# Sample vectors gathered by three loads, last convolution rows transposed on chip, first supertile reordered

## The edit

Three things. First, the sample's vectors lie in DRAM in two arrays with the states' layout, d_gl (128 x 352) and d_sm (128 x 258): the stores are split by half head or by group, some are repeated for each head, and three loads replace the 33 of before. Second, the last three columns of xbc_raw are copied to a buffer of their own by GpSimd, transposed on TensorE in the epilogue and stored as rows; the memset of Pm waits for that copy. The loads of the GLA states of the sample get steps of their own, three of the four at the end of supertile 6. Third, the order of the first supertile: casts and the first two x projections come earlier, the casts of units 5 to 10 too, and the loads of the gates' first halves are issued in the prologue.

```diff
 def prologue():
+    na, nb = normalise(1)
-    out += [("zxn",), ("alr", 0), ("dt", 0), ("wa", 0), ("wcast", 0), ("wcast", 1), ("softplus", 0), ("dtexp", 0), ("rates", 0), ("la", 0), ("scan", 0),
-            ("zxnT",), ("zxnTs",), ("eb", 0), ("ebl", 0)]
+    out += [("wcast", 0), ("wcast", 2), ("zxn",), ("alr", 0), ("dt", 0), ("wa", 0), ("softplus", 0), ("dtexp", 0), ("rates", 0), ("la", 0), ("scan", 0)]
+    out += [("wcast", 1), ("x", 0, 0), ("xraw", 0, 0), ("x", 0, 1), ("xraw", 0, 1), ("eb", 0), ("ebl", 0), ("zxnT",), ("zxnTs",)]
     for cc in range(2):
         out += [("k", 0, cc), ("ktT", 0, cc)]
     for cc in range(2):
         out += [("q", 0, cc), ("qtT", 0, cc)]
-    out += [("wcast", 2), ("x", 0, 0), ("xraw", 0, 0), ("x", 0, 1), ("xraw", 0, 1), ("conv", 0, 0), ("wcast", 3), ("x", 0, 2), ("xraw", 0, 2), ("conv", 0, 1),
-            ("x", 0, 3), ("xraw", 0, 3), ("conv", 0, 2)]
...
+    out += [("wcast", 3), ("wcast", 4)] + na[:2] + nb[:2] + na[2:4]
+    for cc in range(2, 6):
+        out += [("x", 0, cc), ("xraw", 0, cc), ("conv", 0, cc - 2)]
+    out += nb[2:4] + [("conv", 0, 4), ("conv", 0, 5), ("wcast", 5), ("wcast", 6)]
+    out += [("gates",), ("zp", "a"), ("zp", "dt"), ("zdta",), ("zp", "qk"), ("ze", "qk"), ("wcast", 7), ("wcast", 8)]
+    for cc in range(6):
+        out += [("xsil", 0, cc)]
+    return out + [("halo", 0)] + nb[4:]
...
 def first_slot(s):
-    out += at7(("zld",), ("zc",), ("zQ", 0), ("zQ", 1))
+    out += at7(("zld",), ("zldS", 2), ("zc",), ("zQ", 0), ("zQ", 1))
...
+    out += at0(("wcast", 9), ("wcast", 10), ("late",))
...
 def second_slot(s):
+    if s == NSC - 2:
+        out += [("zldS", 0), ("zldS", 1), ("zldS", 3)]
...
             def hT():
...
+                q.wait_ge("halo_ok", NSC)
+                for i, ccs in enumerate((range(4), range(4, 6))):
+                    b = SHORT["cv%d" % i]
+                    claim(b, ("z_dve", at(Z_DVE, "cv%d" % i)))
+                    for cc in ccs:
+                        ins = eng.transpose(bank[b][0:3, (cc % 4) * 128:(cc % 4 + 1) * 128], last[:, cc, :], ident_f[:, :])
+                    done(ins)
...
+                pe_done("cv0")
+                q.wait_ge("h_ok", 2 * NT)
+                done(eng.tensor_copy(out=cst[0], in_=bank[SHORT["cv0"]][0:3, :]))
+                pe_done("cv1")
+                q.wait_ge("xw_ok", NT)
+                q.wait_ge("y_ps", NT)
+                done(eng.tensor_copy(out=cst[1], in_=bank[SHORT["cv1"]][0:3, 0:256]))
...
             def consts():
-                q.wait_ge("out_conv", 48)
+                q.wait_ge("halo_ok", NSC)
                 done(eng.memset(Pm, 0.0))
...
             def halo(s):
                 q.wait_ge("conv_ok", 18 * (s + 1))
-                eng.tensor_copy(out=xbc_raw[:, :, 0:3], in_=xbc_raw[:, :, SC:SC + 3]).then_inc(S["halo_ok"], 1)
+                eng.tensor_copy(out=last[:, :, :] if s == NSC - 1 else xbc_raw[:, :, 0:3], in_=xbc_raw[:, :, SC:SC + 3]).then_inc(S["halo_ok"], 1)
...
             def load():
                 q.wait_ge("halo_ok", NSC)
-                for r in range(3):
-                    eng.dma_start(out=convp[r, :].rearrange("(c p) -> p c", p=128), in_=xbc_raw[:, :, r], allow_slow_non_contiguous=True).then_inc(S["out_conv"], 16)
-                q.wait_ge("xn_ok", NT)
...
-                q.wait_ge("out_conv", 48)
...
+                for name, n in (("z_qk_st", 64), ("z_a_st", 32), ("z_v_st", 32), ("z_g_st", 16), ("z_z_st", 32), ("z_xc_st", 160), ("z_dt_st", 64)):
+                    q.wait_ge(name, n)
+                eng.dma_start(out=fx[:, 0:224], in_=d_gl[:, 0:224]).then_inc(S["z_gl"], 16)
+                eng.dma_start(out=g3, in_=d_gl[0:64, 224:352]).then_inc(S["z_g3"], 16)
+                eng.dma_start(out=fx[:, 352:610], in_=d_sm).then_inc(S["z_s2"], 16)
```

More of the change, by code:

```diff
@@ L65, in z_signals @@
     return {
-        "hT": {"pe": ["hT"], "dve": ["hT"]},
+        "hT": {"pe": ["hT", "cv0", "cv1"], "dve": ["hT", "cv0", "cv1"]},
         "zsq": {"act": ["sq"]}, "zxn": {"pool": ["rs0", "rs1", "xn"]}, "zxnT": {"pe": ["xnT"]}, "zxnTs": {"dve": ["xnT"]},
@@ L170, in first_slot @@
     out += [("ccol", *c)] + rms + norm
-    out += at0(("za",), ("zdAe",), ("wcast", 5), ("wcast", 6))
+    out += at0(("za",), ("zdAe",))
     out += [("v", *c), ("vtok", *c), ("ecum", *c, 0), ("diff", *c, 0), ("ecum", *c, 1), ("diff", *c, 1)]
+    out += at0(("wcast", 9), ("wcast", 10), ("late",))
     out += nx(("x", n, 0), ("xraw", n, 0))
@@ L179, in first_slot @@
     out += nx(("x", n, 2), ("xraw", n, 2), ("q", n, 0), ("q", n, 1), ("qtT", n, 0), ("qtT", n, 1))
-    out += at0(("zp", "x0"), ("ze", "x0"), ("zp", "x1"), ("ze", "x1"), ("wcast", 7), ("wcast", 8))
+    out += at0(("zp", "x0"), ("ze", "x0"), ("zp", "x1"), ("ze", "x1"))
     out += [("mul", *c)]
@@ L186, in first_slot @@
     out += [("o", *c), ("osq", *c), ("t1", *c)]
-    out += at0(("wcast", 9), ("wcast", 10), ("late",), ("zbuf",), ("zbufT",), ("zu",))
+    out += at0(("zbuf",), ("zbufT",), ("zu",))
     out += merge_steps(p, 0)[1:]
@@ L316 @@
         turns = 3
-    if step[0] in ("alr", "wa", "dt", "k", "q", "x", "g", "z", "v", "cum", "xtok", "gt", "ab", "hT", "zp", "zalrT", "zwa", "zbuf", "zu", "zgss"):
+    if step[0] == "hT":
+        parts = ["hT", "cv0", "cv1"]
+    elif step[0] in ("alr", "wa", "dt", "k", "q", "x", "g", "z", "v", "cum", "xtok", "gt", "ab", "zp", "zalrT", "zwa", "zbuf", "zu", "zgss"):
         parts = [step]
@@ L362, in dscr @@
         return nc.dram_tensor(n, shape, F32, kind="Internal").ap()
[L364 to L368, removed]
+    d_gl = dscr("d_gl", [128, 352])
+    d_sm = dscr("d_sm", [128, 258])
     with ExitStack() as st:
@@ L456, in build_program @@
         hout = tmp4[0:64, :, :].rearrange("p a b -> p (a b)").rearrange("p (h n) -> p h n", h=8)
+        cst = [rs[0:3, :, :].rearrange("p a b -> p (a b)"), scrB[0:3, 0:512].bitcast(F32)]
+        last = sb("last", [128, 6, 3], F32)
         xnTs = sb("xnTs", [128, 8, NS], BF16)
@@ L825, in hT @@
             def hT():
-                b = SHORT[("hT",)]
+                b = SHORT["hT"]
                 claim(b, ("z_dve", at(Z_DVE, "hT")))
@@ L1126, in tanh_step @@
                 q.wait_ge("z_g_st", 16)
-                q.wait_ge("z_z_st", 16)
+                q.wait_ge("z_z_st", 32)
                 act(th[m % 2][:, :, :], v4(bank[b][:, :], 2), AF.Tanh, "tg_ok", scale=0.5)
@@ L1170, in evict @@
                     if n == "g":
-                        q.wait_ge("z_qk_st", 32)
+                        q.wait_ge("z_qk_st", 64)
                     if n == "z":
-                        q.wait_ge("z_v_st", 16)
+                        q.wait_ge("z_v_st", 32)
                     act(stgt[0 if n in ("qk", "g") else 1], src[0:NS, :], AF.Identity)
@@ L1209, in kv_z @@
             def kv_z(h):
-                q.wait_ge("z_gl", 128)
+                q.wait_ge("z_gl", 16)
                 if h == 0:
@@ L1229, in g3_z @@
                 act(g3, g3, AF.Silu)
-                q.wait_ge("z_s2", 384)
+                q.wait_ge("z_s2", 16)
                 act(z2, z2, AF.Silu)
@@ L1446, in tgm_step @@
                 q.wait_ge("mrg_ok", 8 * s + m)
-                q.wait_ge("z_xc_st", 48)
+                q.wait_ge("z_xc_st", 160)
                 stt(tg[:, :, :], th[m % 2][:, :, :], 1.0, v4(bank[SHORT[("ab", s, m)]][:, :], 2), ALU.add, ALU.mult, "tgm_ok")
@@ L1503, in hT @@
                 done(eng.tensor_copy(out=hout.rearrange("p (g hh) n -> p hh g n", g=2),
-                                     in_=bank[SHORT[("hT",)]][0:64, :].rearrange("p (hh g n) -> p hh g n", hh=4, g=2)))
+                                     in_=bank[SHORT["hT"]][0:64, :].rearrange("p (hh g n) -> p hh g n", hh=4, g=2)))
+                pe_done("cv0")
[5 more added lines that the diff above has]
+                done(eng.tensor_copy(out=cst[1], in_=bank[SHORT["cv1"]][0:3, 0:256]))
             def xnTs_z():
@@ L1684, in fin, with first_gates, late_weights @@
                 eng.dma_start(out=yp[t * 128:(t + 1) * 128, :], in_=xr[ti][:]).then_inc(S["yst%d" % ti], 16)
-            def late_weights():
-                n = len(W_UNITS)
-                q.wait_ge("wcast_v", n // 2 - 1)
+            def first_gates():
                 for n in ("ga0", "gb0"):
                     eng.dma_start(out=w_block(w_in_bf, n), in_=w_block(w_in, n)).then_inc(S["w_" + n], 16)
+            def late_weights():
                 q.wait_ge("wcast_v", (len(W_UNITS) + 1) // 2)
@@ L1724, in pool_program @@
                 eng.dma_start(out=w_block(w_in_bf, n), in_=w_block(w_in, n)).then_inc(S["w_" + n], 16)
-            run_steps({"xn": xn_step, "ebl": ebl_step, "halo": halo, "mrg": mrg_step, "fsq": fsq, "fin": fin, "late": late_weights, "fold": fold,
+            run_steps({"xn": xn_step, "ebl": ebl_step, "halo": halo, "mrg": mrg_step, "fsq": fsq, "fin": fin, "gates": first_gates, "late": late_weights, "fold": fold,
                        **pool_sample(eng, q)})
@@ L1800, in xres @@
```

(68 more changed lines are left out.)

## The program it belongs to

```python
hn = rmsnorm(x, norm_g); proj = hn @ w_in
q, k, v, g, a_lr, z, xbc, dt_raw, gate_a, gate_b = split(proj)
o, S_new = gla_recurrence(q, k, v, log_a, S0)            # S: 4 heads x 64 x 128
o = rmsnorm(o) * silu(g)
xbc_c, buf_new = causal_conv(xbc, buf, conv_w, conv_b)   # buf_new: last 3 rows x 768
y, h_new = ssd_recurrence(xs, dt, A, B, C, h0)           # h: 8 heads x 64 x 64
y = rmsnorm((y + d_skip * xs) * silu(z))
merged = sigmoid(gate_a) * (o @ w_br_gla) + sigmoid(gate_b) * (y @ w_br_ssd)
return rmsnorm(x + merged @ w_out), S_new, h_new, buf_new
```

## Where the time went without the edit

| | before |
|---|---|
| time, median of 3 | 745.9 us (744.25 to 754.77) |
| the profiled execution: its own time, span of its slowest core | 749.1 us, 747.5 us |
| TensorE matmul busy | 580.9 us (78%) |
| VectorE busy | 432.5 us (58%) |
| ScalarE busy | 360.5 us (48%) |
| GpSimd busy | 146.0 us (20%) |
| DMA traffic | 18779 packets, 56.31 MB, 7200 packets under 512 B |
| share of the chain that ended last | PE 56%, DVE 14%, issue 12%, ACT 11%, DMA 5% |

### Profiler output for the unedited kernel

One profiled execution on the slowest core, in us unless ns is written; L12 is line 12 of the kernel. 1 busy time (PEld: TensorE's weight loads), 2 busy tenths in 40 slices (PEclk: granted clock), 3 DMA queues, 4 the chain that ended last, 5 costly groups with the idle time before them and its releaser, 6 DMA issues.

```text
span 747.5 us, 14791 instructions; the slowest of 8 cores (735.4 to 747.5 us)
## 1 busy us (share of the span) xinstructions
PE 580.9 (78%) x4758; PEld 424.1 (57%) x4758; DVE 432.5 (58%) x911; ACT 360.5 (48%) x731; POOL 146.0 (20%) x229
## 2 busy tenths in 40 slices
PE   1656856979988997998899789988995048947892
PEld 1434644668557865875686568566854037715631
DVE  2453354576676575657475857576663056688433
ACT  2456445654764557364636564665364024633220
POOL 4020011223211230122023102310300012324211
PEclk9977867999999998999899989999998569977997
DMA  8970789500130022003100300030006862445101
GB/s 249 344 243 1 121 133 175 152 1 2 57 114 1 2 88 82 2 1 114 58 1 20 123 31 1 2 112 3 1 1 101 28 109 62 112 113 153 29 29 39
DMA packets 18779, 56.31 MB, mean 75 GB/s; under 512 B 7200, under 2 KB 7760, under 8 KB 16272
## 3 DMA queue, kind: packets, MB, share of 16 engines
q1 hardware_dynamic: 14784, 38.49, 19.9%
q0 software_dynamic: 3776, 16.84, 9.9%
q10 hardware_dynamic: 144, 0.04, 0.1%
HBM read 50.63 MB, written 13.26 MB: 85 GB/s over the span
## 4 chain that ended last, share of the span: by engine, by line
PE 56%; DVE 14%; issue 12%; ACT 11%; DMA 5%; POOL 1%; DVEq 1%; ACTq 0%; SPq 0%; POOLq 0%
PE pb L769 14%; PE pb L556 11%; PE pb L792 8%; PE pb L781 7%; DMA convp<-xbc_raw 4%; PE pb L657 3%; PE pb L633 3%; PE pb L819 2%; DVE xr L1268 2%; DVE cacc L1268 2%; DVE xsT L1268 1%; PE pb L908 1%; ACT L978 1%; DVE y L1268 1%; ACT eb L978 1%
## 5 line engine op out<-in xcount | busy, mean ns | idle before, releaser
L556 PE MATMUL pb<-xnT,w_in_bf 128*128 128x256 bf16 (+1 forms) x1216 | 167.2, 291 | 44.4 <-ACT xsT L978 15.4
L556 PEld LDWEIGHTS pb<-xnT,w_in_bf 128*128 128x128 bf16 (+1 forms) x1216 | 119.0, 103 | 80.7 <-issue 55.0
L769 PE MATMUL pb<-xnT,w_in_bf 128*128 128x256 bf16 x1024 | 125.3, 277 | 0.8 <-DVE tmp L1503 0.7
L769 PEld LDWEIGHTS pb<-xnT,w_in_bf 128*128 128x128 bf16 x1024 | 100.3, 99 | 16.5 <-issue 2.4
L1673 POOL TENSOR_TENSOR mrgT<-tg 128x256 bf16<-128x256 f32 x64 | 51.2, 800 | 188.5 <-DVE tg L1268 186.4
L978 ACT ACTIVATE th<-pb 128x512 f32<-128x512 f32 x64 | 38.1, 595 | 84.1 <-PE pb L769 84.0
L1268 DVE SCALAR_TENSOR_TENSOR tg<-th,pb 128x512 f32<-128x512 f32 x64 | 43.8, 684 | 51.7 <-PE pb L781 39.8
L792 PE MATMUL pb<-wout,mrgT 128*128 128x512 bf16 x256 | 59.6, 387 | 0.5 <-POOL mrgT L1673 0.5
L1268 DVE SCALAR_TENSOR_TENSOR xsT<-xbc_raw,par,xsT 128x256 f32<-128x256 f32 x96 | 52.4, 545 | 11.5 <-ACT xsT L978 4.0
L978 ACT ACT_TABLE_LOAD x35 | 44.9, 1283 | 13.0 <-DMA xt<-xp 7.6
L978 ACT ACTIVATE xbc_raw<-pb 128x256 f32<-128x256 f32 x48 | 18.4, 384 | 59.4 <-PE pb L556 59.1
(11 more groups left out here) (231 smaller groups left out, 949.6 us busy)
## 6 DMA issues: line engine op xcount, KB each, us to landing
xt<-xp SPq DMA_DIRECT2D x16, 512.0 KB, 5.0
xr<-xp SPq DMA_DIRECT2D x16, 512.0 KB, 3.8
yp<-xr POOLq DMA_DIRECT2D x16, 512.0 KB, 3.0
wout<-w_units SPq DMA_DIRECT2D x4, 1024.0 KB, 13.4
w_in_bf<-w_in POOLq DMA_DIRECT2D x4, 1024.0 KB, 19.8
w_in_bf<-w_units SPq DMA_DIRECT2D x3, 1024.0 KB, 16.9
wbrg<-w_units SPq DMA_DIRECT2D x2, 1024.0 KB, 13.1
wbrs<-w_units SPq DMA_DIRECT2D x2, 1024.0 KB, 13.2
```

Source lines behind the costliest of these rows:

```text
L556: ins = eng.matmul(bank[b][0:m, 0:SC], lhsT=w_cols(name, kc, c0, m), rhs=xnT[s % 3][:, kc, :], start=kc == 0, stop=kc == 7)
L769: ins = eng.matmul(bv[:, j, :], lhsT=w_cols(gate, kc, (m % 4) * 128, 128), rhs=xnT[s % 3][:, kc, :], start=kc == 0, stop=kc == 7)
```

## A guess before measuring

The prediction took one transfer, the stores of convp that VectorE's memset awaits, as the bound, not an engine. It summed 745.9 - 32 - 4 + 2 = 711.9, rounded down to 711 us, range 701 to 720.

## On the chip

Change in run time: -4.4%.

The changed kernel takes 716.1 us (median of 4 runs, 715.73 to 716.46); the kernel before took 749.3 us beside it (median of 4, 744.25 to 754.77). The ratio is 0.9555, 95% interval 0.9475 to 0.9636: faster by 4.4%.

What follows compares the result with a forecast made beforehand.

Steps and rivals of the forecast that it cites:

- The stall: First slot of the last supertile: memset of Pm no longer waits for convp's stores, taking TensorE's gap, 32 us, off the path.
- The way back to no gain: Merged sample loads come as late as the old, state updates stall instead of the memset, near 742 us; within 2%: 0.03.
- The reading that the split stores of the sample cost nothing: Merged loads and split stores of the sample cost queue time on SyncE that nobody waits for.
- The epilogue: Stores return as six fp32 transposes, 2.6 us, plus two small VectorE copies; some hides, so 2 us are added.
- The first supertile: At the start, TensorE waits 12.5 us for weight casts; earlier casts and x projections save a third, 4 us.
- The clock: Work without the gap should keep more of TensorE's clock; the sum of 711.9 is rounded down to 711 us.
- the start of the sum: The time of the kernel before, from which the forecast's terms are counted: 745.9 us.

## Review

### Why the prediction was right, and where its terms were off

The main cause of the measured gain is that three element-wise stores of 3 KB each, issued ahead of the sample's loads, left the way. Before, VectorE stood 34.3 us at a memset of the buffer that they read, until the last had landed, on the slowest core (20.3 to 34.3 over the cores), and TensorE 32.2 us behind it; after, 0.5 and 0.3 us. The second cause is the new order of the first supertile. The time was forecast as 711 us, in a range of 701 to 720, and came out as 716.1.

**The stall, forecast as -32 us.** Right in place and nearly in size: -33.8 us of wait on the slowest core, of which 3.3 us returned as work that had been hidden under the wait, so -30.5 us. The forecast counted TensorE's gap and not VectorE's, because VectorE would still wait for TensorE's cumulative sum; it does not, but it waits 1.86 and 1.03 us for ScalarE there. What the forecast did not see is that the stores cost time even where nobody waits for them. With the stores left at their place but no wait for them, and no transposes, the kernel took 724.0 to 732.5 us (the kernel before 751.3 beside it): the loads behind them landed after 28.4 us instead of 4.1, and TensorE stood 26.6 us for the state update. With the same stores issued behind the loads the loads landed after 3.7 us, and the kernel took 711.6 to 722.3 us (the kernel before 758.5 beside it). The Trainium skill, DMA: Bandwidth & Descriptors, section Queues, rings and completion order, says that each DMA engine consumes the descriptors of a ring in order; the trace agrees, with 28.4 us for a load behind the stores and 3.7 us for it ahead of them. One part stays untested. In the kernel before, the program issued the sample's loads only when the stores had landed, and the eight loads of the GLA state were issued between them; on the core with the shortest memset wait, 20.3 us, TensorE then stood another 13.0 us for the sample's state. The stores had landed by then. The change also moved six of those eight loads ahead, and no run puts them back, so their share of the gain is not shown.

**The way back to no gain.** The forecast named late loads as the strongest way to no gain, with GpSimd's 45.3 us wait as its sign. That wait was real but did not come from the number of loads: it fell to 6.9 us with three loads and to 8.9 us with the old 33, and with the 33 loads and old arrays put back alone the kernel took 716.0 to 716.5 us. With the stores put back ahead of the three loads it was 37.8 us. The reading that the split stores of the sample cost nothing held as well.

**The epilogue, forecast as +2 us.** The step that failed in size: it priced the transposes and copies as work. The work is small, 0.92 us of transposes (the forecast had 2.6 us, from a mean duration of 0.43 us in which transposes overlap) and 1.07 us of copies, but the epilogue lost 6.7 us. TensorE's short-lived results rotate over three banks of PSUM; the step now took all three, so the next gate projection had to wait 2.62 us until VectorE, busy with state updates, copied the first one out. Before, that projection went into the next bank ahead of the copy. Behind the gap its 16 matmuls took 3.53 us instead of 1.98, at a granted clock of 0.54. Together this is 4.3 us; another 2.2 us were lost at the seventh gate projection, which ran at the lower clock too, 3.36 us instead of 1.91. With the same transposes moved to two steps that take one bank each, the kernel took 707.5 and 708.1 us, both losses were gone, and 1.7 us more came from the first output projection at the full clock. That the banks caused the wait is shown; why the clock fell at the later projections is open. The Trainium skill, Trainium Kernel Development and Optimization, section Best Practices, says that consistent bubbles can mean that SBUF or PSUM ran out; here it was a single bubble, 2.62 us, and in the run that freed the banks it was gone.

**The first supertile, forecast as -4 us.** The place was right, the size too small. The forecast counted a third of the 12.5 us in which TensorE waited for weight casts. Those waits fell to 2.1 us and VectorE reached the memset 8.9 us earlier. With the old order put back the casts' waits came back at 12.1 us and the kernel took 727.1 and 731.6 us, 11 to 15.5 us more. But the casts' waits do not account for all of it. The forecast feared that early casts would hold up the first decay chain; a new 7.1 us wait of TensorE for VectorE's first additions of the sample came in instead, and all of TensorE's waits in the first 200 us fell only from 58.5 to 53.6 us. In the same stretch the mean granted clock rose from 0.87 to 0.91 on the slowest cores. How the 8.9 us divide between waits and clock is not shown.

**The clock.** The forecast rounded down by 1 us for it. The mean granted clock rose from about 0.904 to 0.92 on both dies, and matmul busy time fell from 580.9 to 579.8 us; how much of the time that gained is not shown.

By the traces the terms are -33.8 + 3.3 (stall), +6.7 (epilogue), -8.9 (order): two errors of about 5 us each, in opposite directions, nearly cancelled, and that is luck. What is left of the miss lies mostly in the start of the sum: it took 745.9 us for the kernel before, which measured 749.3 us beside the changed one.

### What to carry to other kernels

When an engine waits for a transfer of a few KB, look at what else lies behind that transfer in its queue: here, taking the wait away moved the stall to the next load, until the transfer itself moved behind the loads or became rows. Before adding a small step to a tuned order, count the buffers that it takes from a rotation, not only its work: here 2 us of work cost the epilogue 6.7 us, 4.3 of them at the wait for a bank, and none of it once the step took one bank at a time. And do not write off waits at the start of a kernel: here a third of 12.5 us was counted, and the new order was worth 11 to 15.5 us.

### What the runs showed of the hardware

Three stores of 768 single fp32 elements each, 9 KB in all, took 17.4 to 30.6 us to land on the slowest core before, and the wait for them differed from core to core, 20.3 to 34.3 us in one execution. With most of the GLA state's loads out of the way and nobody waiting for them they still took 19.4 to 29.1 us there. The same rows stored as two transfers, 512 and 256 numbers of each row, are issued at 648.2 and 648.7 us in the changed kernel and no step waits for them. Packets under 512 B fell from 7200 to 4566 on the slowest core with that and with the new arrays and loads. A gate projection of 16 matmuls took 1.98 us in the kernel before, at a granted clock of 0.96, and 3.53 us in the changed kernel, at 0.54, where TensorE had run no matmul from 645.0 to 647.3 us, just ahead of it.
